# Feed-forward's first layer: two of three split products joined into one of 512 columns

### What does this kernel compute?

```python
for l in range(DEPTH):                    # 2
    ...
    h = rms_norm(x, ln2_gain[l])          # 256 x 1024
    x = x + jnp.square(jax.nn.relu(h @ w_up[l])) @ w_down[l]   # 1024 x 4096, 4096 x 1024
```

### What was edited?

From the third group of each feed-forward on (g >= 2), the two products with the high weights become one matmul that moves the high and the low activations as 512 columns. They fall into the two halves of one bank; the product with the low weights is added to the second half. A group then takes four banks in place of two. When it is taken out, ScalarE copies the second halves, VectorE adds the first halves, and the relu moves into VectorE's squaring. The high and low activations now lie in one tensor, `f_both`. TensorE's wait before an up slab is for the addition of the group just before.

```diff
+        def multiply_halves(bank, left, both, first_one, last_one):
+            nc.tensor.matmul(bank.rearrange("p (a s) -> p a s", a=2), left[0], both, start=first_one, stop=False,
+                             skip_group_check=True)
+            return nc.tensor.matmul(bank[:, SEQ:2 * SEQ], left[1], both[:, 0, :], start=False, stop=last_one,
+                                    skip_group_check=True)
...
+        def two_parts(both):
+            return both[:, 0, :, :], both[:, 1, :, :], both
...
-                hidden = [sb2(n, [P, KC, SEQ], F32R) for n in ("f_hi", "f_lo")]
-            hi, lo = hidden
+                hidden = two_parts(sb2("f_both", [P, 2, KC, SEQ], F32R))
+            hi, lo, both = hidden
...
                     def up(i, g):
                         if g >= 2:
-                            pe.wait_ge(relu_ready, g - 1)
+                            pe.wait_ge(relu_ready, g)
...
+                                    if g >= 2:
+                                        mm = multiply_halves(banks[:, f, :], (wh[:, kk, cols], wl[:, kk, cols]),
+                                                             both[:, :, k, :], k == 0, k == KC - 1)
+                                        continue
                                     mm = multiply(banks[:, 2 * (g % 2) + f // 2, (f % 2) * SEQ:(f % 2 + 1) * SEQ],
...
-                        nc.scalar.activation(relu[:], hidden_banks(g), ACT.Relu).then_inc(relu_ready, 1)
+                        if g < 2:
+                            nc.scalar.activation(relu[:], hidden_banks(g), ACT.Relu).then_inc(relu_ready, 1)
+                        else:
+                            nc.scalar.copy(relu[:], banks[:, 0:4, SEQ:2 * SEQ]).then_inc(half_copied, 1)
                         act.wait_ge(square_ready, g + 1)
                         nc.scalar.copy(u_hi[:, g % 2, :, :], square[:]).then_inc(high_ready, 1)
...
                     def activate(g):
+                        if g >= 2:
+                            dve.wait_ge(half_copied, g - 1)
+                            nc.vector.tensor_tensor(relu[:], banks[:, 0:4, 0:SEQ], relu[:],
+                                                    ALU.add).then_inc(relu_ready, 1)
                         dve.wait_ge(relu_ready, g + 1)
-                        nc.vector.tensor_tensor(square[:], relu[:], relu[:], ALU.mult).then_inc(square_ready, 1)
+                        if g >= 2:
+                            nc.vector.scalar_tensor_tensor(out=square[:], in0=relu[:], scalar=0.0, in1=relu[:], op0=ALU.max,
+                                                           op1=ALU.mult).then_inc(square_ready, 1)
+                        else:
+                            nc.vector.tensor_tensor(square[:], relu[:], relu[:], ALU.mult).then_inc(square_ready, 1)
                         dve.wait_ge(high_ready, g + 1)
```

More of the change, by code:

```diff
@@ L383, in norm_programs @@
             span = width // per
-            hi, lo = hidden
+            hi, lo = hidden[0:2]
             mine = [n for n in range(T) if n % 2 == 0]
@@ L2483, in feed_forward @@
                 cd_kept = relu[:].rearrange("p (j f) s -> p j (f s)", j=2)
-                hidden = [sb2(n, [P, KC, SEQ], F32R) for n in ("f_hi", "f_lo")]
-            hi, lo = hidden
+                hidden = two_parts(sb2("f_both", [P, 2, KC, SEQ], F32R))
+            hi, lo, both = hidden
             def hidden_banks(g):
                 return banks[:, 2 * (g % 2):2 * (g % 2) + 2, :].rearrange("p b (f s) -> p (b f) s", f=2)
-            with stage("relu_ready", "square_ready", "high_ready", "u_ready", "tile_done", "weights_here", "weights_half",
+            with stage("relu_ready", "half_copied", "square_ready", "high_ready", "u_ready", "tile_done", "weights_here", "weights_half",
                        "zeroed", "tanh_ready", "glu_ready", "tap_done", "gain_here", "x_done", "gained", "raw_summed",
                        "gained_squared", "two_step", "product_ready", "two_rstd", "kept", "gates_out", *CTX_ROW_SIGNALS, *NORM_SIGNALS) as (
-                    relu_ready, square_ready, high_ready, u_ready, tile_done, weights_here, weights_half,
+                    relu_ready, half_copied, square_ready, high_ready, u_ready, tile_done, weights_here, weights_half,
                     zeroed, tanh_ready, glu_ready, tap_done, gain_here, x_done, gained, raw_summed,
```

### What does the profiler show before the change?

How to read it: one execution, slowest core, us unless ns; L and a number is a source line. 1 busy time by engine, 2 the same in 40 slices (tenths; PEclk the granted TensorE clock), 3 DMA queues, 4 the chain that set the end, 5 groups by cost and what they waited for, 6 DMA issues and landing times. The chain is left out here.

```text
span 1088.4 us, 17470 instructions
## 1 busy us (share of the span) xinstructions
PE 1058.4 (97%) x6834; PEld 906.4 (83%) x6834; DVE 751.1 (69%) x1443; ACT 548.5 (50%) x990; POOL 66.6 (6%) x80
## 2 busy tenths in 40 slices
PE   8999999999999999999999999999999999999996
PEld 7877889899998886788999899888886687988875
DVE  5765756655556575687688888789898944834765
ACT  5543835544445453674444444452566833623463
POOL 1000001000000000000000000020041401100000
PEclk9999999999999999999999999999999999999999
DMA  9758045555554557325865556594336332853200
GB/s 338 256 195 333 16 155 163 185 191 198 193 192 162 193 194 264 119 78 161 203 199 184 166 195 197 188 303 130 92 103 235 105 92 99 254 170 117 59 20 40
DMA packets 55333, 183.33 MB, mean 168 GB/s; under 512 B 21076, under 2 KB 33748, under 8 KB 35796
## 3 DMA queue, kind: packets, MB, share of 16 engines
q1 hardware_dynamic: 55252, 182.22, 51.5%
HBM read 179.31 MB, written 2.90 MB: 167 GB/s over the span
## 5 line engine op out<-in xcount | busy, mean ns | idle before, releaser
L237 DVE TENSOR_TENSOR w_lo<-ring,w_hi 128x1024 fp32r<-128x1024 f32 x260 | 317.3, 1223 | 187.0 <-ACT w_hi L231 183.5
L231 ACT CAST w_hi<-ring 128x1024 fp32r<-128x1024 f32 x260 | 271.7, 1053 | 321.1 <-PE banks L293 320.2
L293 PE MATMUL banks<-f_hi,w_hi 128*128 128x256 f32 x512 | 144.1, 281 | 0.1
L293 PE MATMUL banks<-f_hi,w_lo 128*128 128x256 f32 x512 | 143.8, 281 | 0.0
L293 PE MATMUL banks<-f_lo,w_hi 128*128 128x256 f32 x512 | 143.8, 281 | 0.0
L293 PE MATMUL banks<-w_hi,u_hi 128*128 128x512 f32 x256 | 99.9, 390 | 0.0
L293 PE MATMUL banks<-w_hi,u_lo 128*128 128x512 f32 x256 | 99.9, 390 | 0.0
L293 PE MATMUL banks<-w_lo,u_hi 128*128 128x512 f32 x256 | 99.9, 390 | 0.0
L293 PEld LDWEIGHTS banks<-f_hi,w_hi 128*128 128x128 f32 x512 | 96.4, 188 | 1.0 <-issue 0.3
L293 PEld LDWEIGHTS banks<-f_lo,w_hi 128*128 128x128 f32 x512 | 96.5, 188 | 0.5
L293 PEld LDWEIGHTS banks<-f_hi,w_lo 128*128 128x128 f32 x512 | 96.5, 188 | 0.0
(11 more groups left out here) (412 smaller groups left out, 2179.9 us busy)
## 6 DMA issues: line engine op xcount, KB each, us to landing
ring<-in_w_up SPq DMA_DIRECT2D x32, 1024.0 KB, 5.2
ring<-in_w_down SPq DMA_DIRECT2D x32, 1024.0 KB, 5.2
ring<-in_w_in SPq DMA_DIRECT2D x23, 1024.0 KB, 5.2
ring<-in_ab_ada SPq DMA_DIRECT2D x12, 1024.0 KB, 5.4
ring<-in_cd_ada SPq DMA_DIRECT2D x12, 1024.0 KB, 5.2
ring<-in_cd_in SPq DMA_DIRECT2D x12, 1024.0 KB, 5.4
ring<-in_w_out SPq DMA_DIRECT2D x8, 1024.0 KB, 7.1
ring<-in_ab_in SPq DMA_DIRECT2D x16, 512.0 KB, 5.3
```

The costliest lines, as they stand in the source:

```text
L231: nc.scalar.copy(w_hi[:, n % PARTS, :], part_source(key, q)).then_inc(hi_ready, 1)
L237: nc.vector.tensor_tensor(w_lo[:, n % PARTS, :], part_source(key, q), w_hi[:, n % PARTS, :].bitcast(F32), ALU.subtract).then_inc(part_read ...
L293: mm = nc.tensor.matmul(dst, a, b, start=first_one and i == 0, stop=last_one and i == 2, skip_group_check=shares_bank)
```

### How long did it take before?

| | |
|---|---|
| median of three runs | 1091.01 us |
| profiled execution: own time, span | 1090.17 us, 1088.4 us |
| PE (TensorE matmul) busy | 1058.4 us, 97% |
| PEld (weight load) busy | 906.4 us, 83% |
| DVE (VectorE) busy | 751.1 us, 69% |
| ACT (ScalarE) busy | 548.5 us, 50% |
| matmuls of the up slabs (f_hi and f_lo) | 3 x 512, mean record 281 ns |
| matmuls of the down slabs (u_hi and u_lo) | 3 x 256, mean record 390 ns |
| granted TensorE clock, mean | 0.998 |

### Faster or slower?

The kernel now needs 0.63% more time.

The changed kernel took 1098.22 us (median of 4) against 1090.63 us before (median of 4): ratio 1.0063, 95% interval 1.0050 to 1.0077, slower. The sum had given 1096.4 us and the forecast 1095.8 us.

The account below looks back on a forecast made before the run. TensorE was taken to bound the feed-forward. 1091.0 - 3.4 (joined products) + 2.5 (layer 0 stalls) + 6.3 (layer 1 stalls) = 1096.4 us; the stated prediction was 1095.8 us, range 1089.5 to 1100.

Parts of the forecast that it names:

- The sum: The forecast's total for the kernel: 1091.0 - 3.4 + 2.5 + 6.3 = 1096.4 us.
- The clock: Rival explanation for the whole kernel, stated with the experiments: granted clock lower than the 0.998 before; no chance given.
- a joined product saves only 9 ns: Changed slabs, TensorE: one 512-column product (228 ns) replaces two of 256 (237 ns), 384 times, saving 3.4 us.
- the weight load that goes away with each matmul was hidden: TensorE, joined products: the dropped weight load was already hidden; no separate saving counted.
- in layer 0 about 0.85 of the added 1.27 us is slack: Layer 0 down slabs, fourth weight part: 0.85 us slack after hand-off, 0.4 us stall, six times, 2.5 us.
- The forecast's own rows: Layer 0 down slab: fourth part needed about 300.34 + 8.2 = 308.5, its w_lo done at 306.30 + 1.22 = 307.5.
- the forecast's terms: Change in layer 0 alone: 1091.0 - 1.7 + 2.5, about 1091.8 us.
- in layer 1 only 0.2 us is slack: Layer 1 down slabs: part needed at 581.1, ready at 580.86; 1.05 us stall, six times, 6.3 us.
- copy and fused square cost what relu and square did: Activation: ScalarE's copy replacing relu and the fused relu-and-square cost about what they cost before.
- TensorE's wait for the banks: TensorE's later wait for the banks is met a slab earlier; no time added to the sum.
- The other side named in the forecast: Fourth part less urgent, most stalls hidden, neighbouring 256-column product also drops 9 ns: 1086 us; faster by over 0.2% 0.17.

### Why was the prediction right?

The main cause of the slowdown (1098.22 against 1090.63 us, ratio 1.0063): the change adds one VectorE operation of 1.22 us to the activation. ScalarE and VectorE work through the activation before they prepare the fourth and last part of the weights of the down slab (the block of the second product's weights that TensorE is multiplying). TensorE went through these down slabs without a gap before; now it waits for that part in all twelve of them, six in each layer. With the work unchanged and only the fourth part's cast and subtraction moved ahead of the cast and subtraction of the activation's own result (u), the kernel took 1087.37 us (ratio to before 0.9968) and the down slabs fell from 11.34 (layer 0) and 12.14 us (layer 1) to 10.92 us. The clock is not the cause: the granted clock was 1.00 before, in and behind such a wait.

- The forecast held that a joined product saves only 9 ns, since matmul time goes by columns: 118 ns for 256 and 228 ns for 512, so 3.4 us over 384 joined products. Measured: a slab of the first product (an up slab, 32 joined products) went from 11.36 to 11.10 us, 8 ns each and 3.1 us in all; with the three products put back alone the kernel took 1100.49 us against 1097.11 us, 3.4 us more. The forecast held, too, that the weight load that goes away with each matmul was hidden. A load's record is 188 ns long, and a matmul and its load together brought 8 ns, so nearly all of it was; how the 8 ns divide between the two, no run shows. The Trainium skill ("TensorE: Matmul & The Clock Gate", Back-to-back issue gap) gives N / 2.4 + 2.5 ns between single matmuls of N columns at full clock, by which, as an estimate, a matmul less would save 2.5 ns. This trace has 8 ns, and the measurement decides.
- It held that in layer 0 about 0.85 of the added 1.27 us is slack, so 0.4 us of stall for each of six groups of hidden features. Measured: 11.34 - 10.93 = 0.41 us, 2.5 us in six groups. The size is right, but partly by luck, since two small errors cancel. The forecast's own rows give 8.20 - 7.18 = 1.02 us, less the hand-off of 0.05 us that it allowed: 0.97 us of slack and not 0.85. The fourth part came 1.25 us later and the first gap was accordingly 0.52 - 0.23 = 0.29 us; another 0.11 us came because the second matmul after the wait follows by 0.34 us and not 0.23 us, which the forecast did not hold. With the change in layer 0 alone the span grew by 0.9 us, where the forecast's terms give 0.8 us; the timed runs (ratio 0.9993, 0.9984 to 1.0002) show no loss, and the gap between the two is not explained.
- It held that in layer 1 only 0.2 us is slack, because two taps of a convolution (VectorE work of this layer alone) stand ahead of the activation, so 1.05 us for each of six groups and 6.3 us in all. The place and mechanism were right and the term was 0.8 us too small: 12.14 - 10.95 = 1.19 us, 7.1 us in all. The first gap is 1.31 - 0.23 = 1.08 us, nearly as sized; the rest is the same 0.11 us at the second matmul.
- It held that copy and fused square cost what relu and square did. Measured: copy 1.01 us against relu 1.02 us, fused square 1.22 us against 1.22 us. TensorE's wait for the banks does not show up.
- The other side named in the forecast, stalls mostly hidden and a further 9 ns from the 256-column product, did not come: a joined product and the 256-column product behind it took 347 ns (11.10 us / 32), which is 228 + 118 ns within 1 ns.
- Sum of the slabs, -3.1 + 2.5 + 7.1 = +6.5 us; spans +6.8 us; the forecast's sum was +5.4 us. The two comparisons gave ratios of 1.0063 (1.0050 to 1.0077) and 1.0054 (1.0041 to 1.0067), which is +6.9 and +5.9 us. The forecast's stated time, 1095.8 us, lies a little under its own sum, for which no row gave a reason.

Why could one operation on an engine that is 70% busy hold up another? Each engine works in order. When the fourth part's cast was placed first, it started at 573.65 us, 3.0 us into a slab that began at 570.7, and its w_lo ended at 577.58; behind u_hi it started 6.7 us into the slab (580.21 against a slab start of 573.5), and its w_lo ended at 582.70. By the Trainium skill ("TensorE: Matmul & The Clock Gate", Architectural detail: the array is 16× 32×32, not 1× 128×128), ScalarE and VectorE are strict FIFOs; the two traces agree, as in each of them the fourth part's cast and subtraction start at their place in the program, 3.0 and 6.7 us into the slab for the cast.

### What carries over to other kernels?

Price a merged matmul by the time from start to start in a stretch where TensorE never waits, not by the length of a record: there 384 matmuls fewer were worth 3 us, not the 281 ns each that the rows print. Before an operation is added to an engine that runs ahead of TensorE, find the next thing that TensorE takes from it and measure the slack in each stage by itself (1.0 us in one layer, 0.2 us in the other); if the addition is longer, put what TensorE needs first ahead of it, and see that what is pushed back does not land ahead of the next delivery.

### What was not expected of the hardware?

- A wait costs more than its length: after every wait for the fourth part's w_lo the second matmul started 0.34 us after the first in place of 0.23 us, 0.11 us more, twelve times here and in both such waits of the kernel before (in the first down slab of each layer).
- The weight loads of the trace show where the 0.11 us goes. In a stretch without waits a load starts together with the matmul before its own (581.22 beside 581.21), 0.22 us ahead of its own matmul. At the wait the load and its matmul started together (582.75 both), the next load only 0.11 us later (582.86), and its matmul 0.23 us behind it (583.09). So a load that is hidden in the stream stands open after a wait. This is read from the trace; no run changed the loads alone.
